# ConvFFN on eight cores: the SiLU moved behind the next unit's copy, and the last token tile's units moved back at the opening

### What is the reference?

```python
def rms_norm(x, g):
    xf = x.astype(jnp.float32)
    y = xf * lax.rsqrt(jnp.mean(xf * xf, axis=-1, keepdims=True) + EPS)
    return (y * g.astype(jnp.float32)).astype(x.dtype)
...
def conv_ffn(h, w_up, conv_w, conv_b, w_down):
    # gated MLP: [g | v] = h W_up ; g -> causal depthwise conv3 -> SiLU ; (act * v) W_down
    g, v = jnp.split(h @ w_up, 2, axis=-1)
    g = causal_dwconv(g, conv_w) + conv_b
    return (jax.nn.silu(g) * v) @ w_down
...
        h = h + conv_ffn(rms_norm(h, ffn_norm[layer]), ffn_w_up[layer], ffn_conv_w[layer],
                         ffn_conv_b[layer], ffn_w_down[layer])
```

### Which lines change?

It does three things. In units without down-projections, the SiLU is put, like the gate, behind the next unit's copy and taps; in units with them it stays where it was, ahead of the down-projections. In group 0 the two last-tile units are set apart: the order becomes (0,0), (0,1), (0,2), (1,0), (1,1), (0,3), (1,2), (1,3), and so on, as (chunk, tile). The eight scalings of the last tile's norm, before all in one slot behind the norm's `fin`, are spread over four slots, two in each.

```diff
     def opened(nm):
 
-        return [[("sq", nm, 6, 2), ("sqm", nm, 4, 2)], [("sqm", nm, 6, 2)], [("fin", nm)] + scales(nm)]
+        return [[("sq", nm, 6, 2), ("sqm", nm, 4, 2)], [("sqm", nm, 6, 2)], [("fin", nm)] + scales(nm)[0:2]] + [
+            scales(nm)[i:i + 2] for i in (2, 4, 6)]
...
             put(("taps", l, j, tt))
             while lag:
                 put(lag.pop(0))
-            gate = ("gate", l, j, tt)
+            silu, gate = ("silu", l, j, tt), ("gate", l, j, tt)
             if downs:
-                put(*downs)
+                put(silu, *downs)
                 put(gate)
             else:
-                lag.append(gate)
+                lag.extend((silu, gate))
...
-            for j in range(g0, g1):
-                for tt in range(NTT):
-                    ds, todo = todo[:per], todo[per:]
-                    if (j, tt) == (0, 0):
-                        put(("edge", l))
-                        up(0, 0)
-                    else:
-                        up(j, tt, ds)
-                    if (j, tt) == (0, 1):
-                        bk.resize("mb", 8)
-                if j + 3 < NHC:
+            order = [(j, tt) for j in range(g0, g1) for tt in range(NTT)]
+            if gi == 0:
+                order[3:6] = [(1, 0), (1, 1), (0, 3)]
+            for j, tt in order:
+                ds, todo = todo[:per], todo[per:]
+                if (j, tt) == (0, 0):
+                    put(("edge", l))
+                up(j, tt, ds)
+                if (j, tt) == (0, 1):
+                    bk.resize("mb", 8)
+                if tt == 3 and j + 3 < NHC:
                     put(("wup", l, j + 3))
...
                 elif kind == "taps":
                     _, l, j, tt = st
                     g = ("up", l, j, tt, 0)
-                    i = taps_no[st]
                     act.wait_ge(*pe_done.at(g))
                     if j > 0:
                         act.wait_ge(*dve_done.at(("tap", l, j - 1, min(tt + 1, 3))))
                     q.copy(out=Dg.at(512 + tt * 2 * K, TT, F32), in_=bank(g)).then_inc(*act_done.up(("read", g)))
+                elif kind == "silu":
+                    _, l, j, tt = st
+                    i = taps_no[("taps", l, j, tt)]
                     if i >= 2:
                         act.wait_ge(*dve_done.at(("read", ("up",) + taps_of[i - 2][1:] + (1,))))
                     act.wait_ge(*dve_done.at(("tap", l, j, tt)))
```

### What did one profiled run look like?

One profiled execution on the slowest core, in us unless ns is written; L12 is line 12 of the kernel. 1 busy time (PEld: TensorE's weight loads), 2 busy tenths in 40 slices (PEclk: granted clock), 3 DMA queues, 4 the chain that ended last, 5 costly groups with the idle time before them and its releaser, 6 DMA issues.

```text
span 1594.8 us, 23606 instructions; the slowest of 8 cores (1586.8 to 1594.8 us)
## 1 busy us (share of the span) xinstructions
PE 1537.3 (96%) x8088; PEld 734.7 (46%) x8088; DVE 1097.3 (69%) x1875; ACT 565.3 (35%) x1013; POOL 86.4 (5%) x117
## 2 busy tenths in 40 slices
PE   5899999999999999999999999999999999999996
PEld 1344444334444444444356666644444444444442
DVE  2686656787778997776576555336777777777777
ACT  2211124322222222244646666743332222222243
POOL 0000000030300000000000000100000000000000
PEclk9999999999999999999999999999999999999998
DMA  9721312321312131201111111431321213131105
GB/s 183 167 39 22 60 40 42 51 73 27 53 21 47 40 60 27 40 1 29 42 19 27 20 21 21 65 56 21 60 39 19 50 27 54 27 53 27 28 1 211
DMA packets 47460, 76.10 MB, mean 48 GB/s; under 512 B 19504, under 2 KB 21296, under 8 KB 46320
## 3 DMA queue, kind: packets, MB, share of 16 engines
q0 software_dynamic: 25600, 47.45, 18.5%
q1 hardware_dynamic: 21744, 27.14, 5.8%
HBM read 107.61 MB, written 8.39 MB: 73 GB/s over the span
## 4 chain that ended last, share of the span: by engine, by line
PE 90%; DVE 4%; DMA 3%; issue 2%; ACT 1%; DVEq 0%; SPq 0%; ACTq 0%; POOLq 0%
PE ps L635 34%; PE ps L650 19%; PE ps L609 10%; PE ps L626 7%; PE ps L719 4%; PE ps L737 4%; PE ps L721 4%; PE ps L665 3%; PE ps L598 2%; PE ps L686 2%; DMA sb_W<-w_in 2%; DMA sb_h<-xT 1%; PE ps L704 1%; PE ps L694 1%; DVE sb_B L930 1%
## 5 line engine op out<-in xcount | busy, mean ns | idle before, releaser
L635 PE MATMUL ps<-sb_A,sb_W 128*128 128x512 bf16 x2816 | 635.6, 380 | 5.4 <-DVE sb_A L866 3.3
L635 PEld LDWEIGHTS ps<-sb_A,sb_W 128*128 128x128 bf16 x2816 | 274.4, 98 | 344.7 <-issue 19.6
L650 PE MATMUL ps<-sb_B,sb_W 128*128 128x512 bf16 x1408 | 330.1, 379 | 3.7 <-DVE sb_B L930 3.7
L848 DVE TENSOR_TENSOR sb_h<-ps,sb_h 128x512 f32<-128x512 f32 x384 | 258.7, 687 | 69.3 <-PE ps L626 49.0
L790 ACT ACTIVATE sb_E<-sb_E,sb_cst 128x512 f32<-128x512 f32 x176 | 127.0, 722 | 421.4 <-DVE sb_E L922 421.4
L650 PEld LDWEIGHTS ps<-sb_B,sb_W 128*128 128x128 bf16 x1408 | 137.5, 98 | 170.7 <-issue 5.5
L916 DVE TENSOR_SCALAR sb_E<-sb_Dg,sb_cst 128x512 f32<-128x512 f32 x176 | 86.4, 491 | 155.3 <-ACT sb_Dg L786 155.0
L609 PE MATMUL ps<-sb_A,sb_W 128*128 128x512 bf16 x768 | 173.4, 388 | 12.5 <-DMA sb_W<-w_in 6.6
L786 ACT COPY sb_Dg<-ps 128x512 f32<-128x512 f32 x176 | 102.2, 581 | 174.3 <-PE ps L635 174.1
L922 DVE SCALAR_TENSOR_TENSOR sb_E<-sb_Dg,sb_cst,sb_E 128x512 f32<-128x512 f32 x176 | 132.8, 754 | 19.1 <-DVE sb_E L919 0.9
L919 DVE SCALAR_TENSOR_TENSOR sb_E<-sb_Dg,sb_cst,sb_E 128x512 f32<-128x512 f32 x176 | 132.5, 753 | 18.8 <-DVE sb_E L916 0.5
(11 more groups left out here) (91 smaller groups left out, 1026.3 us busy)
## 6 DMA issues: line engine op xcount, KB each, us to landing
sb_W<-w_up POOLq DMA_DIRECT2D x44, 512.0 KB, 5.3
sb_W<-w_down POOLq DMA_DIRECT2D x10, 1024.0 KB, 10.3
sb_W<-w_in POOLq DMA_DIRECT2D x8, 768.0 KB, 9.4
sb_h<-xT SPq DMA_DIRECT2D x3, 2048.0 KB, 11.3
outT<-sb_h SPq DMA_DIRECT2D x3, 2048.0 KB, 7.5
sb_h<-xT SPq DMA_DIRECT2D x4, 512.0 KB, 9.7
sb_W<-w_out POOLq DMA_DIRECT2D x1, 2048.0 KB, 16.6
sb_W<-w_o POOLq DMA_DIRECT2D x8, 256.0 KB, 10.0
```

Source lines behind the costliest of these rows:

```text
L635: ins = q.matmul(bank(st), wv[:, k, half, :], As(k, tt), start=(k == 0), stop=(k == 7))
L650: ins = q.matmul(bank(st), dn_slot(gi)[:, j - GROUPS[gi][0], oc * 128:(oc + 1) * 128], ab(j, tt), start=((gi, j) == todo[0]), stop=((gi, j ...
L848: q.tensor_tensor(out=H(oc, tt), in0=bank(product), in1=H(oc, tt), op=ALU.add).then_inc(*dve_done.up(("read", product)))
```

### How long did it take before?

| | us |
|---|---|
| median of 3 runs | 1595.2 |
| lowest and highest run | 1594.74, 1833.96 |
| the profiled execution | 1596.29 |
| its span, slowest core (core 7) | 1594.8 |
| spans of all cores | 1586.8 to 1594.8 |
| TensorE busy | 1537.3 (96%) |
| VectorE busy | 1097.3 (69%) |
| ScalarE busy | 565.3 (35%) |
| first layer, group 0: first up matmul to first down matmul | 266.87 to 331.01 |
| second layer, group 0: the same | 1108.22 to 1172.37 |

### What was expected?

TensorE was taken to bound both ConvFFNs, with gaps only at their openings. Losses of 2 x 4.5 + 5.6 = 14.6 us, 13 to 14 of them expected back, gave 1581.5 us, between 1579 and 1588.

### What happened to the run time?

Faster: a run takes 1.0% less time than it did.

The changed kernel takes 1580.05 us (median of 6 runs) against 1595.31 us (median of 6): a ratio of 0.9895, 95% interval 0.9882 to 0.9908, so about 1.05% or 15 to 17 us faster; 0.9895 of 1595.31 is 1578.6 us. The medians include runs in which one die ran slower; the ratios leave those runs out.

What follows compares the result with a forecast made beforehand.

Steps and rivals of the forecast that it cites:

- The loss to be won back: At both layers' openings: 2 x 4.5 us before the first down matmul plus 5.6 us of gate waits, 14.6 us.
- The first part: From first up to first down matmul, 64.14 us pass where 59.6 are needed; 4.5 us lost in each layer.
- The waits: Down-projections wait for the gate once banks are full: 5.9 us, about 0.3 inside group 0, so 5.6 for both layers.
- the discount: Only 13 to 14 of the 14.6 us lost at the openings were expected back.
- The chances: Whole kernel: faster by over 2%, 0.01; within 2%, 0.98; slower by over 2%, 0.01.
- The loop: In group 0, copy, taps and SiLU take 3.59 us a unit against TensorE's 3.45, so VectorE falls behind.
- The hold at the last tile: Eight scalings in one block delay unit (0,3); after the change it comes 6.9 us later, scalings finish perhaps 3 us earlier.
- The strongest way to the other side: In group 0, copy of (1,2) waits for taps of (0,3): 3.6 us per layer, nothing gained, 1602 us.

### Why was the prediction close on the time, and wrong about what earns it?

**The main cause.** The whole gain comes from the place of the SiLU in ScalarE's queue. With the SiLU moved behind the next copy and nothing else changed, the kernel took 1578.68 us, a ratio of 0.9895 (0.9875 to 0.9914) to the kernel before; the whole change has 0.9895 (0.9882 to 0.9908). Both kernels need 59.57 us from the first up to the first down matmul of each layer, against 64.14 and 64.15 before. The other two parts, last-tile units later and scalings spread, add nothing that these runs can tell: alone they give 0.9973 (0.9962 to 0.9984), and on top of the SiLU nothing.

**The time: close, from a sum that was too small.** 1581.5 us were forecast, between 1579 and 1588. The median is 1580.05, and the ratio of 0.9895 puts the kernel at 1578.6 us, just under that range. The loss to be won back was worked out as 14.6 us: in each layer 64.14 us up to the first down matmul against 59.6 us for 276 matmuls at 0.216, and 5.6 us of waits at the first downs in both layers. Of this, 13 to 14 us were expected back. The first part was right, with 9.15 us. The waits were mis-sized: by start times they cost 6.51 us, since a listed wait leaves out the overlap with the matmul before it. And the discount had no reason given and nothing came of it: all 15.66 us came back. The chances named only a bound of 2%; the movement of 1.05% is eight times the half width of its interval (0.13%), so the kernel is plainly faster.

**The loop: its pace was right, the place of its bill only in part.** The prediction said that copy, taps and SiLU go round in 3.59 us while TensorE needs 3.45 for a unit, so that VectorE falls behind and TensorE pays at the first down-projections, with about 0.3 us of waits inside group 0. In the changed kernel copies inside group 0 follow each other every 3.45 us, each after a wait for TensorE. With only the first unit's SiLU late, so that the slow loop stays, TensorE reached the first down matmul in the full 59.57 us and then waited 5.9 us in two layers for the gate: the loop's bill by itself. In the kernel before, though, more of the bill fell inside group 0. The last 184 matmuls ahead of the first down, 11.5 units, took 331.01 - 289.78 = 41.23 us, which is 3.59 a unit: TensorE went at the loop's pace. With the loop mended and the hold left, the first layer took 62.16 us instead of 64.14, so about 2.0 of its 4.57 us were the loop's and 2.6 the hold's.

**The hold at the last tile: the step that failed.** The prediction put the hold, for which unit (0,3) waited, down to eight scalings in one block, and gave the cure to the units' new order, which wants the last tile 6.9 us later, and to the spread, by which the scalings were to finish perhaps 3 us earlier than in one block. The spread did the reverse: in the changed kernel the scalings end 14.24 us after the first up matmul, and with the SiLU moved alone their one block ends at 11.54. The new order does remove the hold, but it is not needed. What the prediction missed is that the SiLU's place sets when the scalings can start. Before, ScalarE ran the first unit's SiLU, which waits for the taps, ahead of the norm's Ln and Exp, with a table load in front of the SiLU and another in front of Ln (1.28 us each in the trace). The scalings could begin only 9.79 us after the first up matmul. Behind the next copy, the SiLU lets Ln and Exp go first, without a load in front of them, and the scalings begin at 6.15 us; their block of 5.39 us, unspread, is then in time for the last tile as the fourth unit, and PE shows no gap. With that one SiLU put back in its old place and all others late, the scalings began at 9.79 us again, the hold returned, and the kernel took 1585.02 us. The Trainium skill, "ScalarE: Activation LUTs", section "What ACT_TABLE_LOAD costs", gives about 1283 ns for such a load, and the trace agrees with 1.28 us; the drain of about 1380 ns that it adds for a switch does not show here, where the SiLU ahead of the second load ends at 273.84 us and the load starts at 273.85. Its section "Table sets: the hidden batching unit" says to batch activations by set, and that Ln and Exp share one. The trace agrees there as well: before, a load stood ahead of the SiLU (271.82), of Ln (273.85) and of the next SiLU (284.24), and none between Ln and Exp; after, the opening has one load, ahead of the SiLU (271.03).

**What the order is worth alone.** With the new order and the spread but the SiLU in its old place, the kernel took 1591.96 us. TensorE passed the scalings without a hold and then waited for the gate: 2.2 us a layer were won up to the first down matmul, of the 2.6 that the hold had cost, and the waits at the downs stayed. My own figure for it, 1.2 us a layer, was too small; I did not separate why.

**The parts do not add.** With the late first SiLU alone the time fell by about 0.67%, with all the others late by about 0.64%, together 1.05%. The 2.0 us that the loop cost inside the first layer's group 0 are a part of the difference: they are gone with either cure, since the stretch took 59.57 us in the one kernel and 62.16, the hold alone, in the other.

**The strongest way to the other side** was a wait of the copy of unit (1,2) for the taps of (0,3), now just ahead of it; one turn of the loop lost in each layer, and nothing gained, would have given 1602 us. The wait is there, 1.98 us on ScalarE in the changed kernel, at 288.69, but TensorE shows no gap.

The order of ScalarE's queue is what ties the loop. Before, the copy at 293.35 us, whose matmuls had ended some 7 us earlier, started only as the SiLU ahead of it ended (292.72 + 0.72 us). The Trainium skill, "PSUM — Partial Sum Buffer", section "Engine vs sequencer instructions", says that ScalarE's queue is strictly first in, first out; the trace agrees.

### What carries over to other kernels?

In a queue that runs in order, put the operation whose input is ready ahead of the one that waits for another engine; then compare the round of the loop between the two engines, and not their busy shares, with the time of the engine that should be the limit. ScalarE was busy 35% of the span and VectorE 69%, and their loop still set the pace of group 0 behind the hold, at 3.59 us a unit. When a change has parts, run each alone: here the part with the most lines of planning earned nothing beside the other.

### What did the runs show that I had not expected?

The clock of TensorE fell after most of the holds, and that made them dearer. In the run with all SiLUs late but the first, the slowest core needed 63.73 us in the second layer where it needed 62.16 in the first, with the same waits. The stretches of that core (length, busy time of PE, PEld, DVE, ACT and POOL with instructions, then the granted clock as a share of full speed, DMA share, GB/s):

```profile
279.00:283.00 4.00, 2.57 (x9) 0.81 (x10) 3.90 (x7) 0.00 (x0) 0.00 (x0) 1.00 0.72 136
...
1113.00:1116.50 3.50, 1.94 (x6) 0.48 (x5) 3.50 (x7) 0.00 (x0) 0.00 (x0) 0.98 1.08 204
1116.50:1122.00 5.50, 5.44 (x18) 2.15 (x19) 5.08 (x9) 3.15 (x4) 0.70 (x1) 0.70 0.03 6
1122.00:1130.00 8.00, 8.00 (x38) 3.63 (x37) 7.37 (x13) 3.70 (x7) 0.00 (x0) 1.00 0.42 66
```

In the hold TensorE ran single matmuls with 0.29 us of idle time between them. Behind it the granted clock was 0.70 on average for 5.5 us, of which it was 0.50, so 1.2 instead of 2.4 GHz, from 1116.5 to 1119.5 us; 18 matmuls took what 25 take at 0.216 us. In the first layer, after the same hold, it stayed at 1.00. Over the eight cores and two layers of this run, six stretches took 62.15 or 62.16 us, and the other ten, each with a lower granted clock in or behind the hold, 63.55 to 63.86. What decides it, these runs do not show.

The kernel before shows the same dip after its second hold (0.75 from 1123.5 to 1130 us). It was hidden there: both layers took 64.1 us, and with the loop behind it TensorE would have waited anyway. In the changed kernel the clock is 1.00 through group 0 of both layers, on all cores.

A table load did not run ahead of its activation's wait. Before, ScalarE sat idle for 2.38 us in front of the first SiLU and loaded the table only when the taps were done, so the 1.28 us came on top of the wait; the load at 284.24, after 7.21 us of idle time, shows the same.
